# A two-layer hybrid encoder on one core: TensorE without filler products in seven waits

**Profile.** How to read it: one execution, slowest core, us unless ns; L and a number is a source line. 1 busy time by engine, 2 the same in 40 slices (tenths; PEclk the granted TensorE clock), 3 DMA queues, 4 the chain that set the end, 5 groups by cost and what they waited for, 6 DMA issues and landing times.

```text
span 1342.4 us, 17609 instructions
## 1 busy us (share of the span) xinstructions
PE 1327.3 (99%) x6498; PEld 1116.5 (83%) x6498; DVE 1100.0 (82%) x812; ACT 894.2 (67%) x678; POOL 25.2 (2%) x36
## 2 busy tenths in 40 slices
PE   8999999999999999999999999999999999999997
PEld 7988888878888888888888888888888888888885
DVE  5577666665779888888988888898988889898997
ACT  6354444454467778778777877877787777777774
POOL 1100000000010000000000000000000000000020
PEclk9999999999999999999999999999999999999998
DMA  9958777541989999999999999999999999999960
GB/s 334 319 182 267 250 252 254 187 153 63 371 337 408 390 372 395 381 375 373 401 365 379 394 379 374 374 410 373 361 391 385 374 371 411 364 385 378 377 247 34
DMA packets 160278, 442.69 MB, mean 330 GB/s; under 512 B 7520, under 2 KB 52832, under 8 KB 160240
## 3 DMA queue, kind: packets, MB, share of 16 engines
q1 hardware_dynamic: 158224, 435.84, 87.5%
q0 software_dynamic: 2016, 6.34, 1.4%
HBM read 424.85 MB, written 17.30 MB: 329 GB/s over the span
## 4 chain that ended last, share of the span: by engine, by line
PE 97%; DVE 1%; DMA 1%; issue 0%; ACT 0%; DVEq 0%; SPq 0%
PE pS L1230 10%; PE pS L1232 10%; PE pS L1231 10%; PE pY L1230 8%; PE pY L1232 8%; PE pY L1231 8%; PE pU L1230 5%; PE pU L1231 5%; PE pU L1232 5%; PE pG L1232 5%; PE pG L1230 5%; PE pG L1231 5%; PE pY L1392 3%; PE pS L1512 2%; PE pU L1392 2%; PE pG L1392 1%
## 5 line engine op out<-in xcount | busy, mean ns | idle before, releaser
L778 DVE TENSOR_TENSOR w_lo<-raw,w_hi 128x2048 fp32r<-128x2048 f32 x201 | 459.3, 2290 | 116.8 <-ACT w_hi L547 116.1
L547 ACT ACTIVATE w_hi<-raw 128x2048 fp32r<-128x2048 f32 x201 | 385.2, 1917 | 169.7 <-PE pS L1232 71.8
L778 DVE TENSOR_TENSOR w_lo<-late,w_hi 128x2048 fp32r<-128x2048 f32 x144 | 330.1, 2292 | 53.2 <-ACT w_hi L547 52.2
L547 ACT ACTIVATE w_hi<-late 128x2048 fp32r<-128x2048 f32 x144 | 276.3, 1919 | 88.6 <-PE pY L1232 44.2
L1230 PE MATMUL pS<-w_hi,xT 128*128 128x512 f32 x444 | 173.1, 390 | 0.0
L1232 PE MATMUL pS<-w_hi,xT 128*128 128x512 f32 x444 | 172.9, 389 | 0.0
L1231 PE MATMUL pS<-w_lo,xT 128*128 128x512 f32 x444 | 172.8, 389 | 0.0
L1230 PE MATMUL pY<-w_hi,hT_hi 128*128 128x512 f32 x384 | 150.3, 391 | 0.0
L1232 PE MATMUL pY<-w_hi,hT_lo 128*128 128x512 f32 x384 | 149.6, 390 | 0.0
L1231 PE MATMUL pY<-w_lo,hT_hi 128*128 128x512 f32 x384 | 149.5, 389 | 0.0
L778 DVE TENSOR_TENSOR w_lo<-late_mix,w_hi 128x2048 fp32r<-128x2048 f32 x48 | 110.0, 2292 | 12.8 <-ACT w_hi L547 11.8
(11 more groups left out here) (319 smaller groups left out, 1974.2 us busy)
## 6 DMA issues: line engine op xcount, KB each, us to landing
raw<-in_moe_w_gate_dram SPq DMA_DIRECT2D x64, 1024.0 KB, 7.0
late<-in_moe_w_up_dram SPq DMA_DIRECT2D x64, 1024.0 KB, 7.0
raw<-in_moe_w_down_dram SPq DMA_DIRECT2D x56, 1024.0 KB, 7.2
late<-in_moe_w_gate_dram SPq DMA_DIRECT2D x40, 1024.0 KB, 6.9
late<-in_moe_w_down_dram SPq DMA_DIRECT2D x40, 1024.0 KB, 6.4
raw<-in_moe_w_up_dram SPq DMA_DIRECT2D x24, 1024.0 KB, 7.5
late_mix<-in_moe_w_up_dram SPq DMA_DIRECT2D x24, 1024.0 KB, 6.8
raw<-in_w_in_dram SPq DMA_DIRECT2D x16, 1024.0 KB, 7.0
```

The source lines that it names most:

```text
L547: act.activation(slot_hi(n), slot_raw(n), ACT.Copy).then_inc(hi_ready, 1)
L778: dve.tensor_tensor(slot_lo(n), slot_raw(n), slot_hi(n).bitcast(F32), ALU.subtract).then_inc(lo_ready, 1)
```

**Starting point.**

| What | Value |
|---|---|
| median of three runs | 1345.21 us |
| the profiled execution's own time | 1344.27 us |
| its span, mean granted TensorE clock | 1342.4 us, 0.997 of full speed |
| TensorE matmul busy | 1327.3 us (99%) |
| VectorE busy, ScalarE busy | 1100.0 us (82%), 894.2 us (67%) |
| chain that ended last | TensorE 97%, VectorE 1%, DMA 1% |
| records of filler products in all | 140, two for each filler |
| the 16 fillers ahead of the first norm | 32 records from 1.61 us, lasting 6.79 us |
| logits: last product group | starts at 373.04 us, lasts 1.09 us |
| products and the clock at the end | last one starts at 1332.45 us, lasts 0.39 us |

**Reference program.**

```python
for i in range(DEPTH):                       # 2
    hn = rmsnorm(h, norm_mix_g[i])
    h = h + hybrid_mixer(hn, w_in[i], ..., w_out[i])
    hn = rmsnorm(h, norm_ffn_g[i])
    if i % 2 == 0:
        h = h + swiglu(hn, dense_w_gate[0], dense_w_up[0], dense_w_down[0])
    else:
        h = h + moe_swiglu(hn, router_w[0], moe_w_gate[0], moe_w_up[0], moe_w_down[0])
return rmsnorm(h, norm_final_g)

def moe_swiglu(h, router_w, wg, wu, wd):
    logits = h @ router_w
    top_v, top_i = lax.top_k(logits, 2)
    gates = softmax(top_v)
    combine = sum(one_hot(top_i, 8) * gates[..., None], axis=-2)
    for e in range(8):
        out = out + combine[..., e:e + 1] * swiglu(h, wg[e], wu[e], wd[e])
```

**Modification.**

`keep_clock` is no longer called in the waits ahead of the norms of the dense stage, of mixer 1 and of routing (9, 9 and 12 fillers), in the three waits inside routing (3, 9 and 4) and ahead of the scatter that ends an item (8). The 16 fillers ahead of the first norm stay. Nothing else is changed.

```diff
@@ mix
                 pieces = (3 + CT) * layer
-                if layer > 0:
-                    keep_clock(pG, 9)
                 turn_normed(2 * layer)
@@ route
             def route():
-                keep_clock(pG, 12)
                 turn_normed(3)
                 pe.wait_ge(rwlo_ready, 1)
                 hi_first(pY0[0:E, 0:SEQ], lambda k: rw_hi[:, k, :], lambda k: rw_lo[:, k, :], 3)
                 lo_last(pY0[0:E, 0:SEQ], lambda k: rw_hi[:, k, :], 3).then_inc(logits_done, 1)
-                keep_clock(pG, 3)
                 pe.wait_ge(lgT_ready, 1)
                 for t in range(NT):
                     last = pe.transpose(pY1[:, t * E:(t + 1) * E], lgT[:, t * P:(t + 1) * P], ident[0:E, 0:E])
                 last.then_inc(logits_turned, 1)
-                keep_clock(pG, 9)
 
                 pe.wait_ge(sel_ready, 1)
                 pe.matmul(pG[:, 0:E], before[:, :], sel[:, 0, :], start=True, stop=True)
@@ route
                     pe.matmul(dst[:, 0:E], own[:, :], sel[:, 1, :], start=False, stop=True).then_inc(ranks_done, 1)
-                keep_clock(pU, 4)
                 gather(1)
@@ item
                 if ahead:
                     return
 
-                keep_clock(pS[2], 8)
                 pe.wait_ge(pickT_ready, turn + 1)
```

**Estimate beforehand.** TensorE, busy 99% of the span, was taken to set the time. From 1345.2 us, 0.2 came off for filler delays and 2.5 was added for routing's clock fall: 1347.5 us, range 1344.9 to 1352.

**Outcome.** Run time stayed within half a per cent, up by 0.25%.

The changed kernel takes 1348.91 us (median of 8 runs, 1347.75 to 1350.2). The kernel before took 1345.14 us in its 8 runs beside them (1344.22 to 1346.95). The ratio is 1.0025, with a 95% interval of 1.0016 to 1.0034: slower by 0.25%, with 3.8 us between the medians. (The ratios in this document come from all the runs; the medians alone would give 1.0028 here.) The profiled execution took 1349.63 us, and its span is 5.5 us longer than that of before.

What follows compares the result with a forecast made beforehand.

Steps and rivals of the forecast that it cites:

- Routing: From 373.9 to the gather at 379.2, few tiny products remain without fillers; the clock falls there, costing 2 to 3 us.
- The estimate of 4 to 6 us at half clock: Gather and first expert products, all on the path, would run this long at half clock, costing 2 to 3 us.
- The norms: Dense, mixer 1 and routing norms: idle waits of 2.3 to 2.6 us, broken by transposes, bring no clock fall.
- the upper end of its range: Slow side: the norm waits drop the clock too, at 2 us each, giving 1352 us.
- The end: Ahead of the last scatter, VectorE's additions set the time, so removing the eight fillers there gives nothing.
- The small gain: Routing waits: fillers slightly hold up real work, so removing them takes 0.2 us off the path.
- within 0.2% of the kernel before: Whole kernel: tiny products keep the clock up and the fillers' delays go, giving 1345.0 us; chance of this outcome 0.50.

**Why the prediction was right, and where its steps were not.**

**The cause.** The kernel became slower because TensorE's granted clock can fall from 2.4 to 1.2 GHz when its waits are empty, and the work behind the waits, all of it on the path, runs at the lower clock until it has risen again. In the trace of the changed kernel the clock read 0.50 behind the dense norm, behind the norm of mixer 1 and in the gather; these three places lost 1.12, 1.21 and 2.58 us. With the fillers inside routing put back the kernel took 1346.83 us instead of 1348.91, and the gather was back at its old pace. The runs without a trace agree: the changed kernel's four runs at a mean granted clock of 0.991 took 1349.63 to 1350.2 us, its four at 0.993 took 1347.75 to 1348.18.

**It is the clock, not the waiting.** With the fillers of only two norms taken out, TensorE stood idle for 2.24 us ahead of the dense norm, as it does in the changed kernel, but there the clock happened to stay up: the stretch from the first transposes to the first gate product took 3.07 us, against 3.08 in the kernel before. The next such wait, with the clock down behind it, cost 0.8 us.

**Routing: forecast and met.** The prediction put the fall between the logits and the gather and priced it at 2 to 3 us. In the trace the clock fell at about 381.4 us, among the rank products and 1.6 us ahead of the gather, and it cost 2.58 us from the end of mixer 1 to the first expert product, and 2.54 from the gather to the first expert product in the trace of a kernel with only the fillers inside routing out. That was one of that kernel's two slowest runs: its median was only 1.3 us above the kernel before, and five of its eleven runs, at a mean granted clock of 0.997, took under 1346 us, so the fall does not seem to come in every run. The estimate of 4 to 6 us at half clock was short, as the windows add up to 6.8 us (each 2 us window times its missing share of the clock, times two). Half of that would be 3.4 us; less was lost, because part of it lay in waits for VectorE. The Trainium skill, in "TensorE: Matmul & The Clock Gate", section "HAM oscillation — how this bites in real kernels", prices a throttled stretch at its length times (1 - 1.2/2.4), so at half of it. By that rule, as an estimate, the dense norm's 3.4 us at the low clock would cost 1.7 us; the trace has 1.12, so here the rule gives too much.

**The norms: the step that failed.** The prediction expected no fall behind idle waits of 2.3 to 2.6 us that are broken by transposes, and kept such a fall only for the upper end of its range, at 2 us each. The only fall it could see before was one at the end, 2.8 us after the last product. In the changed kernel the clock fell behind two of three such norms, for the dense norm about 4 us after TensorE had run dry (93.9 to 98.0), although eight records of transposes had run in between. The two falls cost 1.12 and 1.21 us, not 2 us each. And it is not the same wait each time: the dense norm lost its clock in two of the three kernels whose wait there was empty, mixer 1 in two of three, routing's norm in one of three. The Trainium skill, same page, section "What's actually happening", says that the watch on activity runs freely and does not start with the kernel, so the point of change varies; the traces agree, as far as the place of the fall moves between kernels whose waits are equally long.

**The end: the other step that failed.** The last eight fillers were said to give nothing, since VectorE's additions set the time there. They did hold something up. In the traces before and after the change, with them the last scatter product starts 0.63 us after VectorE's first addition (1332.45 against 1331.82), without them 0.25 us before it (1337.77 against 1338.02). VectorE then gets to its end loop about 0.95 us earlier (1.12 instead of 2.07 us after that addition), and its first reciprocal comes 0.03 us after ScalarE's root instead of 0.77. That gave back 0.75 us. It shows in all five traces without the eight fillers and in none of the three with them.

**The small gain.** The fillers' own delay in routing was put at 0.2 us. With only the fillers inside routing out it measured 0.10 us up to the selection.

**The total.** 1345.2 - 0.2 + 2.5 gave 1347.5 us. What the trace shows is - 0.1 + 2.7 for routing, + 2.3 for the two norms that the sum left out, and - 0.75 for the end: 4.2 us, and 3.8 in the medians, 1348.91 us. The direction and the main mechanism were right, and the time lay inside the range of 1344.9 to 1352. That the sum came so near is partly luck, as two omitted terms of opposite sign, 2.3 and - 0.75 us, made most of the miss of 1.4 us. And the forecast time lay within 0.2% of the kernel before, which had the higher chance, 0.50; what came, slower by more than 0.2%, had been given 0.47.

**What is left open.** With a single trace of each kernel, the share of runs in which a given wait loses its clock is not known. With half of the fillers the trace shows only 0.2 us lost behind the start, while the median is 1.9 us above the kernel before. Also open is why the program ended 3.7 us later behind its last scaling when the last eight fillers alone were out: that kernel had a median of 1347.46 us against 1345.43, so taking them out did not pay by itself. And with the fillers of the two norms out, 0.9 of the 1.7 us lost in the trace was a wait of ScalarE for the stores of the routed rows, which the kernel before does not have.

**What to carry to other kernels.**

Filler products in a wait ahead of critical TensorE work can buy the clock for that work: here 54 of them, nearly all hidden, were worth 3.8 us. A wait can't be cleared from one trace: gaps of 2.24 us kept the clock in some kernels and lost it in others, and half of the fillers still let it fall in routing. Where a wait is followed by little TensorE work and another engine's next steps hang on it, fillers can delay them, as at the end of this kernel by 0.75 us; but with those eight alone out the kernel was slower in the median, so such a change has to be measured as well.

**What the runs showed of the hardware that was not expected.**

- The clock may fall while TensorE is at work again: behind the dense norm it fell at about 98.0 us, in the middle of transposes that had begun at 96.13.
- The granted clock is full at the start in every trace, while the first 32 filler records take 6.8 us in the kernel before and 5.3 to 6.0 us in the others, against 2.2 us for 18 records later; in seven of eight traces, all but that of the kernel before, it then fell for a while between 10 and 20 us, and the end of mixer 0 came 1.3 to 2.4 us later. That is a scatter as large as most single effects studied here.
- VectorE's control flow runs ahead of its arithmetic: in the kernel before the loop behind the last item starts at 1333.89 us, while the last additions run to 1334.54. With the scatter finished 0.9 us earlier relative to the first addition, that loop started 0.95 us earlier.
- Part of what a fall costs may be time that another wait would have taken (argued, not tested): in three of the five traces with the gather at full clock ScalarE's first activation waited 0.2 to 0.9 us for the indirect stores of the rows; in the three with a slow gather it never did.
